# TensorE's order in three attentions: the values of two units one behind the other, the scores of two units one behind the other

## The chip, the cores and the metric

The kernel runs on one core of a Trainium2 chip. The metric is the device time of one execution in microseconds (us). Before the change three runs gave 1866.55, 1867.26 and 1868.49 us; their median, 1867.26 us, is what the prediction is compared with. All rows of a profile come from one more execution of the same kernel, which took 1867.66 us and has a span of 1865.9 us.

## The reference, cut to what matters

Two transformer blocks run one after the other on 512 tokens of width 1024, in float32. Three mixers hold five attentions, each with 512 queries and causal in blocks of 128 queries (one more mask selects 128 keys per query in the last of them):

```python
# moba (8 heads): s = q k^T * scale + bias;        p = softmax(s);  o = p v
# diff (4 pairs): p = softmax(q1 k1^T) - lam * softmax(q2 k2^T);    o = rms_norm(p v)
# fox  (8 heads): s = q k^T * scale + c_q - c_k;   p = softmax(s);  o = p v
# stick-breaking (8 heads): a = product of sigmoids along the keys; o = a v
# dsa  (8 heads): s = q k^T, only the 128 best keys of each query;  o = softmax(s) v
h = h + concat(attention_1, attention_2) @ w_out
```

Around the mixers stand RMS norms, a gated feed-forward part and matrix products with large weights, which take most of the time and which the change does not touch.

## The kernel before, in words

The program is written by hand, engine by engine: each engine has its own list of instructions in the order of the code, and waits on semaphores (counters) for the others. Nothing is reordered by a scheduler.

The big products split each float32 operand into a high and a low part and do three products per tile (lines 426 to 428). The weights come in slabs of 2048 columns: SyncE loads one, ScalarE (ACT) makes the high part, VectorE (DVE) the low part.

An attention is cut into units. A unit is one block of 128 queries of one pair of heads (two "lanes"). The four blocks of a pair see 128, 256, 384 and 512 keys, so this document calls the units of a pair, in order, the 128, the 256, the 384 and the 512 unit. The moba attention has 16 units, diff and fox 16 each and run as one list of 32, stick-breaking and dsa 16 each and run as one list of 32. Unit k passes through these steps:

- scores (TensorE, line 602): q times k for both lanes into one or two banks of PSUM. In the parts of the second and third mixer where other matrix products run between the units, all units share one pair of banks, and scores wait (semaphore `taken`) until the unit before has been read out of them; elsewhere there are two pairs, used in turn.
- taken (DVE, line 1493): adds the mask, writes into a ring of four units, and finds the row's limit; for stick-breaking ACT does this step (line 1026).
- exps (ACT, line 1017): the exponentials of both lanes, with their sum.
- factors (DVE, lines 1507 to 1518): divides by the sum; for stick-breaking a product along the keys (line 1501).
- turn (TensorE, line 621): transposes the blocks of 128 columns into PSUM, one bank for each lane. It waits for factors (`pr`), and for the banks: the unit before must have been moved out of them (`pt`).
- move (ACT, line 1037): copies the transposed unit to SBUF, into one of two places.
- values (TensorE, line 650): the transposed unit times v. It waits for move (`pt`).

Every engine runs a loop over i and handles different units in one turn of it, so that units overlap. TensorE's turn i before the change: scores of unit i+3, then (in the second mixer, for i below 24, and at the start of the third) two or three "fillers", that is parts of the next weight slab's product, then turn of unit i, then values of unit i-1. ACT's turn i: exps of unit i+3, then move of unit i, then the head's output where a pair is complete (line 1083). DVE's turn i: taken of unit i+3, factors of unit i+2, and after these other work of the stage: the convolution's steps beside moba (line 1436), the slabs and the evacuation of the fillers' banks in the second mixer (lines 1448, 1455 and 1239), the search for the largest scores beside stick-breaking (lines 1728 and 1740). ACT's and DVE's order stands in their own `attend` functions.

Of the kernel before, what the change touches and what calls it, by code (L numbers as in the profile page):

```python
# [25 lines left out]
ACT = mybir.ActivationFunctionType  # L26
# [3 lines left out]
P = 128  # L30
# [110 lines left out]
AHEAD = 3  # L141
# [53 lines left out]
def build(nc, weights, vectors, x_in, positions, bias_rows, buckets, uk, uv,  # L195
# [4 lines left out]
    with ctx:  # L200
        def sb(name, shape, dt=F32):
            return ctx.enter_context(nc.sbuf_tensor(name, shape, dt))
# [9 lines left out]
        tmp = sb("tmp", [P, 6, S])  # L212
# [12 lines left out]
        def col(name, i=0):  # L225
            return vec[:, COL[name] + i:COL[name] + i + 1]
# [29 lines left out]
        ps = ctx.enter_context(nc.psum_tensor("ps", [P, 8, 512], F32))  # L256
        BX, BT, BO = 3, 4, 6
# [8 lines left out]
        def lane_rows(lane):  # L266
            return slice(HD * lane, HD * lane + HD)
# [19 lines left out]
        def lanes_of(u):  # L287
            return (0,) if u.kind == "diff" else (0, 1)

        sem = {name: ctx.enter_context(nc.semaphore("s_" + name)) for name in SEMS}  # L290
# [116 lines left out]
        def _(pe):  # L407
            def wait(name, value):
                pe.wait_ge(sem[name], value)
# [214 lines left out]
            def values(u):  # L624
                wait("pt", 2 * u.n + 2)
                if u.first and u.group >= 2:
                    wait("oev", u.group - 1)
                if u.t == 2 and u.first and u.p % 2 == 0:
                    j = {"diff": (6, 7), "fox": (10, 13)}[u.kind][u.p // 2]
                    wait("qkv", QKV["in2"] + j)  # L630
                if u.kind == "diff" and u.m == 0:
                    wait("rtok", 1)
                    wait("cq_ev", 1)
                if u.kind == "sb" and u.m == 0:
                    wait("dv", 5)
                    wait("k_ev", 4)
                q = slice(u.qt * P, (u.qt + 1) * P)
                for b in range(u.qt + 1):
                    for lane in lanes_of(u):
                        h = 2 * u.p + lane  # L640
                        p = PT[u.t][:, (2 * u.n + lane) % 4, b * P:(b + 1) * P]
                        if u.kind == "diff":
                            vv, dst = v2[:, b, 512 + u.p * P:512 + (u.p + 1) * P], ps[:, BO + u.group % 2, q]
                        else:
                            if u.kind == "sb" and b < u.qt:
                                vv = v_steps[b][:, h * HD:(h + 1) * HD]
                            else:
                                vv = (v4 if u.kind == "dsa" else V[u.t])[:, b, h * HD:(h + 1) * HD]
                            dst = ps[lane_rows(lane), BO + u.group % 2, q]
                        m = pe.matmul(dst, vv, p, start=b == 0, stop=b == u.qt)  # L650
                m.then_inc(sem["pv"], 1)
# [21 lines left out]
            def filler(name, j, step):  # L673

                n = BASE[name] + j
                if step == 0:
                    wait("wlo", n + 1)
                    wait("qkv", QKV[name] + (j if name == "in2" else j - 1))
                if name == "in3" or j not in TOKENS:
                    last = feature_major(n % 2, 2, a_hi, a_lo, step, 1, step == 0, step == DC - 1, at=step)  # L680
                else:
                    t, dst = step // 2, ps[:, 2 + step // 4, (step // 2 % 2) * 256:(step // 2 % 2) * 256 + 256]
                    for k in range(step % 2 * 4, step % 2 * 4 + 4):
                        c = k * 256
                        ah, al = a_hi[:, k, t * P:(t + 1) * P], a_lo[:, k, t * P:(t + 1) * P]
                        pe.matmul(dst, ah, w_hi[:, n % 2, c:c + 256], start=k == 0, stop=False)  # L686
                        pe.matmul(dst, ah, w_lo[:, n % 2, c:c + 256], start=False, stop=False)
                        last = pe.matmul(dst, al, w_hi[:, n % 2, c:c + 256], start=False, stop=k == DC - 1)
                if step == 7:
                    last.then_inc(sem["slab"], 1)  # L690

            def attend(run, steps={}):
                n, kind = len(run), run[0].kind
                for i in range(-AHEAD, n + 4):
                    if i + AHEAD < n:
                        scores(run[i + AHEAD])
                    for j, step in steps.get(i, ()):
                        filler(f"in{run[0].t}", j, step)
                    if 0 <= i < n:
                        turn(run[i])  # L700
                    if 1 <= i <= n:
                        values(run[i - 1])
                    if 0 <= i - 3 < n and run[i - 3].last and run[i - 3].kind == "diff":
                        h = run[i - 3].p
                        wait("df_sq", h + 1)
                        if i < n and run[i].kind != "diff":
                            wait("pt", 2 * run[i].n + 2)
                        if h:
                            wait("df_ln", h)
                        pe.matmul(ps[:, BT + 1, :], ones, tmp[:, 0, :], start=True, stop=True  # L710
                                  ).then_inc(sem["df_sum"], 1)
# [119 lines left out]
        def _(act):  # L831
            A = nc.scalar

            def wait(name, value):
                act.wait_ge(sem[name], value)
# [219 lines left out]
            def attend(run, filled={}, spare=lambda i: None):  # L1055
                n, kind = len(run), run[0].kind
                ends = {i: u for i, u in enumerate(run) if u.last}
                for i in range(-AHEAD, n + 6):
                    a = i + AHEAD
                    if a < n:  # L1060
                        if run[a].kind == "sb":
                            sticks(run[a])
                        else:
                            if run[a] is runs_of(3)[1][0]:
                                act.preload_act_table_set("natural_log_exp_and_others")
                            exps(run[a])
                    norms = {k: ends[i - k] for k in (2, 4) if i - k in ends and ends[i - k].kind == "diff"}
                    if 4 in norms:
                        u = norms[4]
                        wait("df_sum", u.p + 1)  # L1070
                        A.activation(tmp[:, 0, :], ps[:, BT + 1, :], ACT.Ln, bias=col("eps"),
                                     scale=1.0 / P).then_inc(sem["df_ln"], 1)
                    if 0 <= i < n:
                        move(run[i])
                    if i in filled:
                        split(BASE["in2"] + filled[i] + 2)
                    spare(i)
                    u = evicted(run, i)
                    if u is not None:
                        if u.kind == "fox" and u.p == 0:  # L1080
                            wait("slab", BASE["in2"] + 13)
                        wait("pv", u.n + 1)
                        A.copy(a_hi[:, out_chunk(u), :], ps[:, BO + u.group % 2, :]).then_inc(sem["ahi"], 1)
                    if 2 in norms:
                        u = norms[2]
                        wait("pv", u.n + 1)
                        if u.p:
                            wait("oev", u.group)
                        A.activation(tmp[:, 0, :], ps[:, BO + u.group % 2, :], ACT.Square
                                     ).then_inc(sem["df_sq"], 1)  # L1090
                    if 4 in norms:
                        u = norms[4]
                        wait("df_ln", u.p + 1)
                        A.activation(tmp[:, 0, :], tmp[:, 0, :], ACT.Exp, scale=-0.5).then_inc(sem["df_root"], 1)
                    if filled and i in LATER:
                        u = ends[4 * LATER[i] + 3]
                        wait("oev", u.group + 1)
                        A.copy(a_hi[:, 4 + u.p, :], qk2[:, 8 + u.p, :]).then_inc(sem["ahi"], 1)
# [20 lines left out]
            for j in range(10):  # L1119
                n, o = BASE["in1"] + j, PAIR["in1"] + j  # L1120
# [9 lines left out]
                if j >= 4:  # L1130
                    wait("slab", n + 1)
                    bank = ps[:, 2 * (o % 2):2 * (o % 2) + 2, :]
                    if j < 8:
                        A.activation(qk1[:, 2 * (j - 4):2 * (j - 4) + 2, :], bank, ACT.Copy,
                                     scale=SCALE if j < 6 else 1.0).then_inc(sem["qkv"], 1)
# [13 lines left out]
            for c in range(4):  # L1149
                wait("ln_dve", 5 + c)  # L1150
                A.activation(tmp[:, c, :], cacc[:, c, :], ACT.Silu, bias=col("ln_b", c),
                             scale=col("ln_g", c)).then_inc(sem["ln_act"], 1)
# [831 lines left out]
```

## Time and profile before

| what | value |
|---|---|
| median of three runs | 1867.26 us |
| the profiled execution, its span | 1867.66 us, 1865.9 us |
| TensorE busy | 1798.7 us, 96% of the span |
| VectorE, ScalarE, GpSimd busy | 1103.9, 745.1, 132.0 us |
| TensorE's share of the chain that ended last | 89% |
| moba, 135.2 to 185.5 us | TensorE busy 37.98 of 50.30 us |
| diff and the first half of fox, 665.8 to 740 us and on to about 798 us | fillers between the units |
| stick-breaking, 1365 to 1400 us | TensorE busy 31.21 of 35.00 us |
| dsa, 1412 to 1452 us | TensorE busy 33.12 of 40.00 us |

TensorE is the engine that bounds the kernel as a whole, but the attentions that have no fillers leave it waiting for others. The table gives shares of stages for that reason.

### The profile page before, as it was taken

The page shows a single profiled execution, that of the slowest core. Times are in us where ns is not written, and L with a number is a line of the kernel's source. Part 1 is how long each engine was busy: PE and PEld are TensorE (multiplying, and loading weights), DVE is VectorE, ACT ScalarE, POOL GpSimd, SP SyncE. Part 2 cuts the span into 40 slices and gives each one's busy share as a digit, 9 for nine tenths or more (in the row PEclk, how much of TensorE's full clock was granted, in tenths as well). Part 3 has the DMA queues.
Part 4 walks back from the last instruction along what each step waited for, and adds up shares of the span by engine and source line. Part 5 has one row for each costly group of instructions (what it writes and reads, how often), then busy time and mean ns, then how long its engine had stood idle before and what let it go on. Part 6 is the DMA issues. An engine that isn't in the chain of part 4 may idle for free.

```text
span 1865.9 us, 23444 instructions
## 1 busy us (share of the span) xinstructions
PE 1798.7 (96%) x8882; PEld 1450.9 (78%) x8882; DVE 1103.9 (59%) x1652; ACT 745.1 (40%) x1061; POOL 132.0 (7%) x123
## 2 busy tenths in 40 slices
PE   5997999999999999989999999999997999999998
PEld 4884788888887777768888888887854788888887
DVE  6999454444333676554766763347997366776423
ACT  4226543333323235444444442223256344444321
POOL 0100100000011110631000000100000100000000
PEclk9999999999999999989999999999999999999999
DMA  4420132232232521202332232333310132232231
GB/s 158 158 91 24 45 113 90 90 104 99 90 113 91 167 71 46 68 23 91 98 105 90 90 112 92 113 111 97 109 46 1 46 113 90 90 109 93 91 113 68
DMA packets 27495, 168.27 MB, mean 90 GB/s; under 512 B 3451, under 2 KB 5627, under 8 KB 8353
## 3 DMA queue, kind: packets, MB, share of 16 engines
q1 hardware_dynamic: 23840, 158.24, 24.9%
q0 software_dynamic: 1920, 6.42, 1.2%
q10 hardware_dynamic: 1664, 2.62, 0.5%
q8 instruction: 50, 0.82, 0.2%
q14 instruction: 21, 0.17, 0.0%
HBM read 163.04 MB, written 2.13 MB: 89 GB/s over the span
## 4 chain that ended last, share of the span: by engine, by line
PE 89%; DVE 6%; ACT 2%; issue 1%; DMA 0%; SPq 0%; DVEq 0%; ACTq 0%
PE ps L426 26%; PE ps L428 26%; PE ps L427 26%; PE ps L621 2%; PE ps L650 1%; PE ps L602 1%; DVE ring L1501 1%; ACT ring L1017 1%; PE ps L439 1%; PE ps L441 1%; PE ps L440 1%; DVE ring L1493 1%; DVE w_lo L1239 1%; DVE score L1728 1%; PE ps L686 0%
## 5 line engine op out<-in xcount | busy, mean ns | idle before, releaser
L426 PE MATMUL ps<-a_hi,w_hi 128*128 128x512 f32 x1616 | 635.1, 393 | 9.5 <-DVE a_lo L1245 3.8
L428 PE MATMUL ps<-a_hi,w_lo 128*128 128x512 f32 x1616 | 629.5, 390 | 0.0
L427 PE MATMUL ps<-a_lo,w_hi 128*128 128x512 f32 x1616 | 629.5, 390 | 0.0
L426 PEld LDWEIGHTS ps<-a_hi,w_hi 128*128 128x128 f32 x1616 | 303.7, 188 | 84.6 <-issue 16.2
L427 PEld LDWEIGHTS ps<-a_lo,w_hi 128*128 128x128 f32 x1616 | 303.7, 188 | 63.6 <-issue 1.4
L428 PEld LDWEIGHTS ps<-a_hi,w_lo 128*128 128x128 f32 x1616 | 303.6, 188 | 63.8
L1239 DVE TENSOR_TENSOR w_lo<-raw,w_hi 128x2048 fp32r<-128x2048 f32 x82 | 192.6, 2349 | 222.4 <-ACT w_hi L844 222.4
L844 ACT CAST w_hi<-raw 128x2048 fp32r<-128x2048 f32 x82 | 156.1, 1904 | 312.7 <-PE ps L428 272.8
L426 PE MATMUL ps<-h_hi,w_hi 128*128 128x512 f32 x516 | 200.7, 389 | 0.0
L427 PE MATMUL ps<-h_lo,w_hi 128*128 128x512 f32 x516 | 200.7, 389 | 0.0
L428 PE MATMUL ps<-h_hi,w_lo 128*128 128x512 f32 x516 | 200.7, 389 | 0.0
L1353 DVE TENSOR_TENSOR tmp<-ps,tmp 128x512 f32<-128x512 f32 x66 | 45.6, 692 | 175.0 <-PE ps L428 158.1
L1404 DVE SCALAR_TENSOR_TENSOR tmp<-tmp,vec 128x510 f32<-128x510 f32 (+1 forms) x176 | 120.0, 745 | 0.0
L1393 DVE TENSOR_TENSOR w_lo<-raw,w_hi 128x2048 fp32r<-128x2048 f32 x44 | 100.9, 2292 | 21.8 <-ACT w_hi L994 19.8
L427 PEld LDWEIGHTS ps<-h_lo,w_hi 128*128 128x128 f32 x516 | 96.8, 188 | 20.2
L426 PEld LDWEIGHTS ps<-h_hi,w_hi 128*128 128x128 f32 x516 | 96.8, 188 | 20.1
L428 PEld LDWEIGHTS ps<-h_hi,w_lo 128*128 128x128 f32 x516 | 96.8, 188 | 20.1
L994 ACT CAST w_hi<-raw 128x2048 fp32r<-128x2048 f32 x44 | 84.2, 1914 | 47.0 <-PE ps L428 46.9
L1017 ACT ACTIVATE ring<-ring,stat 128x128 f32<-128x128 f32 (+3 forms) x128 | 70.9, 556 | 69.3 <-DVE stat L1493 69.2
L1007 ACT ACTIVATE tmp<-tmp 128x512 f32<-128x512 f32 x44 | 27.8, 632 | 157.6 <-DVE tmp L1404 157.6
L352 POOL TENSOR_TENSOR tmp<-tmp 128x512 f32<-128x512 f32 x28 | 36.9, 1316 | 733.1 <-ACT tmp L857 731.4
L621 PE MATMUL ps<-sq_f,ring 128*128 128x128 f32 x360 | 60.9, 298 | 27.7 <-ACT pT L1037 22.9
(241 smaller groups left out, 2012.1 us busy)
## 6 DMA issues: line engine op xcount, KB each, us to landing
raw<-weights_dram SPq DMA_DIRECT2D x148, 1024.0 KB, 4.8
bias_t<-bias_rows_scratch POOLq DMA_DIRECT2D x8, 256.0 KB, 4.8
ncb<-decay_rows_scratch POOLq DMA_DIRECT2D x8, 256.0 KB, 5.2
xT<-x_in_dram ACTq DMA_DIRECT2D x4, 256.0 KB, 5.7
xT<-x_in_dram SPq DMA_DIRECT2D x4, 256.0 KB, 8.9
ring<-qk ACTq DMA_DIRECT2D x32, 32.0 KB
out_dram<-xT SPq DMA_DIRECT2D x4, 256.0 KB, 2.1
v<-pT POOLq DMA_DIRECT2D x1, 1016.0 KB, 6.6
```

The costliest lines, as they stand in the source:

```text
L352: nc.gpsimd.tensor_tensor(tmp[:, 3, :], tmp[:, 0, :] if c == 1 else tmp[:, 3, :], tmp[:, c % 2, :], ALU.add).then_inc(sem["acc"], 1)
L426: pe.matmul(dst, wh, hi[:, k0 + k, :], start=start and k == 0, stop=False)
L427: pe.matmul(dst, wh, lo[:, k0 + k, :], start=False, stop=False)
L428: last = pe.matmul(dst, wl, hi[:, k0 + k, :], start=False, stop=stop and k == nk - 1)
L621: m = pe.transpose(ps[:, BT + lane, b * P:(b + 1) * P], e[:, b * P:(b + 1) * P], ident)
L844: A.copy(w_hi[:, n % 2, :], raw[:, n % 2, :]).then_inc(sem["whi"], 1)
L994: A.copy(w_hi[:, n % 2, :], raw[:, n % 2, :]).then_inc(sem["whi"], 1)
L1017: A.activation(e, e, ACT.Exp, bias=stat[:, slot, 0:1], scale=-1.0, accum_out=stat[:, slot, 1:2]).then_inc(sem["ex"], 1)
L1239: Vv.tensor_tensor(w_lo[:, n % 2, :], raw[:, n % 2, :], w_hi[:, n % 2, :].bitcast(F32), ALU.subtract).then_inc(sem["wlo"], 1)
L1353: Vv.tensor_tensor(tmp[:, first, :], ps[:, bank + first, :], tmp[:, 5, :], ALU.mult).then_inc(sem["evg"], 1)
L1393: Vv.tensor_tensor(w_lo[:, n % 2, :], raw[:, n % 2, :], w_hi[:, n % 2, :].bitcast(F32), ALU.subtract).then_inc(sem["wlo"], 1)
L1404: step = Vv.scalar_tensor_tensor(out=to, in0=tmp[:, g, 0:S - lag], scalar=w, in1=to, op0=ALU.mult, op1=ALU.add)
```

## The change

TensorE's loop over i now tells even from odd turns. In an even turn it does the scores of unit i+3 first, then fillers, the turn of unit i, and the values of the two units i-2 and i-1. In an odd turn it does the fillers, the turn of unit i, and then the scores of unit i+3. So the scores of unit i+3 of an odd turn and those of the even turn behind it stand one behind the other (units 0 and 1, 2 and 3, and so on), and so do the values of two units. On ACT one instruction moves: the logarithm of the diff attention's norm stands ahead of the exps of its turn instead of behind. Nothing is added or taken away, on any engine.

```diff
             def attend(run, steps={}):
                 n, kind = len(run), run[0].kind
                 for i in range(-AHEAD, n + 4):
-                    if i + AHEAD < n:
+                    even = i % 2 == 0
+                    if even and i + AHEAD < n:
                         scores(run[i + AHEAD])
                     for j, step in steps.get(i, ()):
                         filler(f"in{run[0].t}", j, step)
                     if 0 <= i < n:
                         turn(run[i])
-                    if 1 <= i <= n:
-                        values(run[i - 1])
+                    if even:
+                        for k in (i - 2, i - 1):
+                            if 0 <= k < n:
+                                values(run[k])
+                    elif i + AHEAD < n:
+                        scores(run[i + AHEAD])
...
                 for i in range(-AHEAD, n + 6):
                     a = i + AHEAD
+                    norms = {k: ends[i - k] for k in (2, 4) if i - k in ends and ends[i - k].kind == "diff"}
+                    if 4 in norms:
+                        u = norms[4]
+                        wait("df_sum", u.p + 1)
+                        A.activation(tmp[:, 0, :], ps[:, BT + 1, :], ACT.Ln, bias=col("eps"),
+                                     scale=1.0 / P).then_inc(sem["df_ln"], 1)
                     if a < n:
                         if run[a].kind == "sb":
                             sticks(run[a])
...
-                    norms = {k: ends[i - k] for k in (2, 4) if i - k in ends and ends[i - k].kind == "diff"}
-                    if 4 in norms:
-                        u = norms[4]
-                        wait("df_sum", u.p + 1)
-                        A.activation(tmp[:, 0, :], ps[:, BT + 1, :], ACT.Ln, bias=col("eps"),
-                                     scale=1.0 / P).then_inc(sem["df_ln"], 1)
                     if 0 <= i < n:
                         move(run[i])
```

TensorE's order in the middle of the moba attention, before. L602 are scores (their width tells the unit), L621 transposes of a turn, L650 values:

```order
L602 MATMUL ps<-qk 128x128 x2
L621 MATMUL ps<-sq_f,ring 128x128 x4
L650 MATMUL ps<-pT,v 64x128 x2
L602 MATMUL ps<-qk 128x256 x2
L621 MATMUL ps<-sq_f,ring 128x128 x6
L650 MATMUL ps<-pT,v 64x128 x4
L602 MATMUL ps<-qk 128x384 x2
```

The same place now:

```order
L602 MATMUL ps<-qk 128x128 x2
L602 MATMUL ps<-qk 128x256 x2
L621 MATMUL ps<-sq_f,ring 128x128 x6
L650 MATMUL ps<-pT,v 64x128 x6
L621 MATMUL ps<-sq_f,ring 128x128 x8
L602 MATMUL ps<-qk 128x384 x2
L602 MATMUL ps<-qk 128x512 x2
```

The turn of four transposes (a 256 unit) that stood between the scores of the 128 and the 256 unit now stands ahead of both, and so do the values. Behind the scores of the 128 unit there is only one group of scores before the next turn; before there were a turn, values and a group of scores.

TensorE's order in the diff attention with its fillers (L426 to L428), with the semaphores waited for, before:

```order
L621 MATMUL ps<-sq_f,ring 128x128 [waits s_pt,s_pr]
L621 MATMUL ps<-sq_f,ring 128x128
L650 MATMUL ps<-pT,v 128x128 [waits s_oev,s_pt]
L602 MATMUL ps<-qk 128x256 [waits s_taken]
L602 MATMUL ps<-qk 128x256
L426 MATMUL ps<-a_hi,w_hi 128x512
```

And now:

```order
L621 MATMUL ps<-sq_f,ring 128x128 [waits s_pt,s_pr]
L621 MATMUL ps<-sq_f,ring 128x128
L602 MATMUL ps<-qk 128x128 [waits s_rope,s_taken]
L602 MATMUL ps<-qk 128x128
L602 MATMUL ps<-qk 128x256 [waits s_taken]
L602 MATMUL ps<-qk 128x256
L426 MATMUL ps<-a_hi,w_hi 128x512
```

The scores of the 256 unit wait on `taken` directly behind those of the 128 unit, which write the same two banks; before, two fillers, a turn and values stood between the two.

## Rows read from the trace of the kernel before

**Rows 1.** Waits of TensorE: who waited for whom: us in total, times, longest.

```profile
PE ps L621 <- ACT pT L1037: 22.9, 20, 4.1
```

**Rows 2.** Windows: stretch, length, busy us (and count) per engine, TensorE's clock, DMA.

```profile
135.20:185.50 50.30, 37.98 (x306) 23.62 (x304) 45.98 (x141) 35.01 (x102) 0.00 (x0) 0.93 0.06 22
665.80:740.00 74.20, 71.80 (x448) 56.95 (x447) 49.46 (x126) 34.94 (x88) 4.84 (x6) 1.00 0.17 58
1365.00:1400.00 35.00, 31.21 (x276) 18.77 (x272) 34.65 (x71) 22.75 (x56) 0.00 (x0) 1.00 0.09 31
1412.00:1452.00 40.00, 33.12 (x308) 21.37 (x304) 25.95 (x99) 28.78 (x90) 0.00 (x0) 1.00 0.00 1
```

**Rows 3.** Timeline of TensorE in dsa: start, length, what [idle before it].

```profile
1423.99 0.49 PE L602 MATMUL ps<-qk 64*128 64x128 f32 x4
...
1434.11 0.49 PE L602 MATMUL ps<-qk 64*128 64x128 f32 x4
1435.46 0.63 PE L621 MATMUL ps<-sq_f,ring 128*128 128x128 f32 x4 [0.86 <-ACT pT L1037]
...
1436.38 0.70 PE L602 MATMUL ps<-qk 64*128 64x256 f32 x4
1437.02 0.87 PE L621 MATMUL ps<-sq_f,ring 128*128 128x128 f32 x6
1437.82 0.66 PE L650 MATMUL ps<-pT,v 128*64 128x128 f32 x8
1438.41 0.92 PE L602 MATMUL ps<-qk 64*128 64x384 f32 x4
1439.96 1.06 PE L621 MATMUL ps<-sq_f,ring 128*128 128x128 f32 x8 [0.64 <-ACT pT L1037]
1440.96 0.88 PE L650 MATMUL ps<-pT,v 128*64 128x128 f32 x12
1441.77 1.13 PE L602 MATMUL ps<-qk 64*128 64x512 f32 x4
```

**Rows 4.** Timeline of DVE and ACT in the same stretch.

```profile
1435.00 0.28 DVE L1493 CUSTOM_DVE_ANT_0 ring<-ps,selm 128x128 f32<-128x128 f32 x1
...
1435.37 0.41 ACT L1017 ACTIVATE ring<-ring,stat 128x128 f32<-128x128 f32 x1
...
1436.15 0.63 ACT L1037 COPY pT<-ps 128x256 f32<-128x256 f32 x2
...
1436.67 0.60 ACT L1083 CAST a_hi<-ps 128x512 fp32r<-128x512 f32 x1
...
1437.30 0.69 DVE L1556 TENSOR_TENSOR a_lo<-ps,a_hi 128x512 fp32r<-128x512 f32 x1 [0.80 <-ACT a_hi L1083]
...
1439.37 0.83 ACT L1037 COPY pT<-ps 128x384 f32<-128x384 f32 x2
...
1440.10 0.62 ACT L1017 ACTIVATE ring<-ring,stat 128x384 f32<-128x384 f32 x1
...
1441.30 1.06 ACT L1037 COPY pT<-ps 128x512 f32<-128x512 f32 x2
```

**Rows 5.** Timeline with fillers: first filler behind the scores, end of line 1493's second lane.

```profile
702.30 0.47 PE L426 MATMUL ps<-a_hi,w_hi 128*128 128x512 f32 x1
...
702.89 0.08 DVE L1493 DVE_READ_ACCUMULATOR2_ANT stat<- 128x1 f32 x1
...
711.71 0.50 PE L426 MATMUL ps<-a_hi,w_hi 128*128 128x512 f32 x1
...
712.88 0.08 DVE L1493 DVE_READ_ACCUMULATOR2_ANT stat<- 128x1 f32 x1
```

**Rows 6.** Timeline of DVE: the last fillers' banks are emptied.

```profile
796.78 1.23 DVE L1455 TENSOR_TENSOR v<-ps,small 128x1024 f32<-128x1024 f32 x1 [1.18 <-PE ps L688]
```

**Rows 7.** Windows in the last part of fox.

```profile
813.50:817.00 3.50, 1.59 (x18) 1.06 (x18) 2.61 (x8) 2.13 (x5) 0.00 (x0) 1.00 0.00 0
817.00:823.80 6.80, 6.30 (x32) 4.68 (x34) 3.07 (x7) 4.45 (x13) 0.00 (x0) 0.50 0.01 2
```

## Prediction

> **What bounds the kernel now.** I read the page first: TensorE is busy for 96% of the span, so outside the attentions every TensorE instruction counts, and the change touches none of those. Then TensorE's waits, longest first: behind the wait for the first data, the largest is the turn (line 621) waiting for ACT's move, 22.9 us in 20 waits [rows 1]. So the turn is where the attentions are held, and the turn's release must be followed. Third, windows for each attention [rows 2]: with fillers (665.8 to 740 us) TensorE is busy for 71.80 of 74.20 us, so there it is the bound. In moba (37.98 of 50.30) and dsa (33.12 of 40.00) it waits for a loop through other engines; in moba DVE is nearly full as well (45.98 of 50.30). In stick-breaking DVE is the bound, 34.65 of 35.00 us. Last, the timelines of TensorE, DVE and ACT in dsa [rows 3, 4], to see the loop link by link.
>
> The loop: ACT does the exps of unit i+3 ahead of the move of unit i, and neither is reordered. So the turn of unit i+1 cannot start before scores of i+3, taken, exps and move of i are through. Before, TensorE has a turn, values and the next scores to do in that time. A group of four units takes 10.12 us (scores of the 128 unit at 1423.99 and at 1434.11), and TensorE waits in it only 0.86 and 0.64 us for the move [rows 3].
>
> **The change, part by part.** No instruction is added. What moves is how much TensorE has between the scores of a unit and the turn that hangs on them. For the first unit of a pair (128 or 384) that is now only the second unit's scores.
>
> *Attentions without fillers.* Durations from rows 3 and 4. From one start to the next, scores take 0.64 us at 256 keys (1436.38 to 1437.02), so 0.43, 0.86 and 1.07 at 128, 384 and 512 by the step of 0.21 in their lengths. A turn takes 0.80 (384) and 1.00 (512), and by the same step 0.4 and 0.6 for the small ones. Values take 0.59 for 8 matmuls and 0.81 for 12, so 0.15 for the group and 0.055 each. From taken to the first exp it is 0.37 at 128, the exps of a 128 unit take 0.78 (1435.37 to 1436.15) and of a 384 unit 1.20 (1440.10 to 1441.30); 256 and 512 lie at 1.0 and 1.4. From the copy's start to the turn it is 0.59 at 384 (1439.37 to 1439.96), and 0.1 less or more per step. From scores to taken I take 0.15, an estimate between 0.03 (ACT's output to DVE's a_lo) and 0.4 (DVE late, 1434.60 to 1435.00).
>
> Pair 128/256, from the 128 unit's scores: scores end 0.49, taken starts 0.64, exps 1.0 to 1.8, then the copy, and the turn of the 384 unit at 2.3. TensorE was done with both scores at 1.07: it waits 1.2. Turn and two groups of values (0.80 + 0.81) last to 3.9. Meanwhile ACT copies (0.63) to 2.4 and does the last pair's output (0.60) to 3.0, DVE's a_lo (0.69) ends at 3.75, and only behind it comes taken of the 256 unit. Its exps run from 4.2 to 5.2, and the turn of the 512 unit starts at 5.8 after a wait of 1.9 and ends at 6.8.
>
> Pair 384/512: scores end 0.92, taken 1.07, exps 1.7 to 2.9, copy of 512, turn of the 128 unit at 3.6; both scores were done at 1.93, a wait of 1.7. Turn and values (0.4 + 0.81 + 0.9) last to 5.7; ACT's copies, the exps of 512 and the copy of 128 release the next turn at 5.75, which ends at 6.35.
>
> Together 13.15 us against 10.12: 3.0 us more per four units. Dsa has seven such pairs behind its first, which stands in a wait that both versions have: 3.5 groups, +10.6. Moba has three groups behind a start that waits anyway: +9.1. That its DVE is almost full speaks against any of it being absorbed. Bounds, from the handover of 0.03 to 0.4 in each of two chains per pair: 2.5 to 4 us a group.
>
> *With fillers.* 13 pairs share one pair of banks, so the second scores wait until DVE has read out the first. Before, a filler starts in that place: at 702.30 behind a 128 unit and at 711.71 behind a 384 unit; DVE's last read ends at 702.97 and 712.96 [rows 5]. With 0.1 for the wake-up the waits are 0.77 and 1.35 us. Seven pairs of the first and six of the second kind: 13.5 us. The turns don't wait here, since a filler of two steps stands between. Something comes back: one entry into scores and one into values less per pair. An entry is worth 0.15 us for values (above) and 0.2 for turns (1.00 less eight times 0.10): 0.3 a pair, 3.9 in all. The rest is +9.6.
>
> The Trainium skill, TensorEngine Tiling (Array Packing), section Overview, Key Properties, says that changing the tiling mode drains TensorE, and scores (64 rows), turns and values (64 columns) are three modes. The 0.15 to 0.2 us agree with it. By this rule alone the change would pay; that is a rival below.
>
> *The passage out of the fillers.* Unit 27 is the first to use the second pair of banks and waits until the last filler's banks are empty. Before, DVE empties them at 796.78 for 1.23 us [rows 6]. Now DVE does taken and factors of unit 26 first, whose scores TensorE gives only one turn later: about 0.15 + 1.1 + 1.2 + 1.23 behind these scores, 3.4 us as TensorE's wait (0 if DVE's other work is earlier, 3.9 if later). The rest of fox, two pairs, is in part bound by GpSimd's masks and its own waits: +2 (-2 to +5).
>
> *Stick-breaking.* DVE sets the pace and keeps its two units of lead. At its start the scores of units 0 and 2 now stand behind fillers, and DVE runs dry once: +2 (0 to 4).
>
> *The clock.* From 813.5 to 817 TensorE was busy for 1.59 of 3.5 us, and the next 6.8 us show a granted clock of 0.50, the 1.2 GHz level [rows 7]. In the new pair 128/256 the stretch from 2.3 to 5.8 is as thin: 1.6 of 3.5. At half speed the pair behind it goes from 6.35 to about 8.4. There are six such places (three in dsa, two in moba, one in fox); I charge half of them, +6 (0 to +24, if the clock stays low through most of both stages).
>
> *ACT's logarithm* moves ahead of the exps. It waits for a sum that TensorE does at the end of the turn before, and the fillers cover the exps behind it: 0 (up to 0.7 for each of four if they did not).
>
> Sum: 10.6 + 9.1 + 9.6 + 3.4 + 2 + 2 + 6 = 42.7 us. On the profiled execution's 1867.66 us that is 1910.4; it lies 0.4 above the median, so 1910.
>
> **The rivals.** First, the clock: each thin stretch is followed by half speed and the slower TensorE doesn't make up for it. For it: rows 7. Against: dsa's 33.12 of 40.00 ran at 1.00 [rows 2]. 36.7 + 24 gives 1928. Second, the turns outside the fillers are covered: ACT and DVE are far enough ahead that only the scores' wait of the filled stage stays, 9.6 and the 3.4: 1880. Against it stands the 0.86 us that the turn waits today with more work ahead of it. Third, the other side: the change is faster, since TensorE enters 2 groups less for each of 40 pairs, at 0.15: 12 us, 1855. It decides from the point where the move is through before both scores are done, so 1.07 us behind the start of the pair 128/256; the rows give 2.3. By the skill's rule on the drain it would be the result wherever TensorE never waits. Fourth, the waits of today, 22.9 us [rows 1], only change their place, and nothing moves: 1867.
>
> **How the numbers follow.** Forecast 0.62, the clock 0.2, turns covered 0.12, faster 0.03, no change 0.03. The low end takes 2.5 us a group (16), 9.6, no clock and no cost at fox's end: 1888, a little above the second rival, which I leave out in half. The high end takes the first rival with 2 us on top: 1930. A measurement of this kernel can tell about 0.2%, 4 us; faster 0.03, same 0.03, slower 0.94.
>
> **What would show it.** In the new profile: the turn's wait for ACT's move should go from 22.9 to 50 us or more, with waits near 1.2, 1.7 and 1.9 us in a pattern of four units; four units of dsa should take 13 us; scores should wait for DVE's line 1493 some 13 times, 0.8 and 1.4 us; the matmul count stays. I would be wrong if the scores' wait is there but dsa keeps its 10 us, if DVE turns out late at the first scores of a pair, so that the waits with fillers are twice as long, or if most of the loss stands at a clock of 0.50.

## The result, and the profile after

The changed kernel takes 1907.26 us (median of four runs, 1905.27 to 1911.25), the kernel before 1867.29 us beside it. The ratio is 1.0218, with a 95% interval of 1.0204 to 1.0232: slower by 40 us, where the forecast said 1910. The profiled execution took 1911.25 us (span 1909.4), 43.5 us more span than the one before.

A ledger by stages first. Each stage ends with the last values (line 650) of its attention; moba starts with its first scores (line 602). The times are read from TensorE's timeline.

| us of the profiled execution | before | after | difference |
|---|---|---|---|
| up to moba's first scores | 135.3 | 136.9 | +1.6 (no instruction moved here; the other kernels of this case have 135.5 to 137.3) |
| moba | 50.3 | 61.5 | +11.2 |
| to the end of the second attention (diff, fox, fillers) | 639.8 | 657.6 | +17.7 |
| to the end of the third (stick-breaking, dsa) | 625.5 | 638.5 | +13.0 |
| rest | 414.9 | 414.9 | 0 |

Five lines were added ahead of most of the code, so ACT's move is line 1042 now (1037 before), the exps 1022, DVE's taken 1498, its factors 1512 to 1523, and its line 1455, which empties the fillers' banks, 1460. TensorE's waits after (who waits for whom: us in total, times, longest), the answer to [rows 1]:

```profile
PE ps L621 <- ACT pT L1042: 43.7, 43, 4.9
...
PE ps L602 <- DVE stat L1498: 12.9, 14, 1.2
PE ps L621 <- DVE ring L1517: 7.5, 6, 1.3
...
PE ps L602 <- DVE v L1460: 3.2, 1, 3.2
...
PE ps L426 <- DVE v L1460: 2.8, 1, 2.8
```

The turn's wait for the move has about doubled, and a new group stands under it: scores that wait for DVE's taken, 14 times. The windows of the stages, the answer to [rows 2] (stretch, length, busy us per engine, clock): moba, the first fillers, and three groups of four units in dsa.

```profile
136.90:198.40 61.50, 41.33 (x306) 28.23 (x305) 46.23 (x141) 35.12 (x102) 0.00 (x0) 0.83 0.06 18
683.20:757.40 74.20, 64.01 (x381) 49.97 (x380) 41.68 (x111) 28.23 (x76) 4.79 (x6) 0.98 0.17 58
...
1449.98:1489.22 39.24, 24.43 (x229) 16.63 (x228) 22.71 (x90) 23.20 (x76) 0.00 (x0) 1.00 0.01 1
```

With fillers TensorE was full before (71.80 of 74.20 us) and now has 10 us of gaps in a window of the same length. In dsa it is busy for 62% of the stretch, 83% before. The clock column is 1.00 in dsa, but 0.83 in moba, where it was 0.93.

One group of four units in dsa (TensorE's timeline), to be laid beside [rows 3]. `x8` in a line of scores are two units one behind the other.

```profile
1463.06 0.93 PE L602 MATMUL ps<-qk 64*128 64x128 f32 x8
1465.29 0.85 PE L621 MATMUL ps<-sq_f,ring 128*128 128x128 f32 x6 [1.30 <-DVE ring L1517]
1466.07 0.88 PE L650 MATMUL ps<-pT,v 128*64 128x128 f32 x12
1468.60 1.07 PE L621 MATMUL ps<-sq_f,ring 128*128 128x128 f32 x8 [1.66 <-ACT pT L1042]
1469.60 1.77 PE L602 MATMUL ps<-qk 64*128 64x384 f32 x8
1473.16 0.30 PE L621 MATMUL ps<-sq_f,ring 128*128 128x128 f32 x1 [1.79 <-ACT pT L1042]
...
1473.87 1.75 PE L650 MATMUL ps<-pT,v 128*64 128x128 f32 x28
1475.55 0.66 PE L621 MATMUL ps<-sq_f,ring 128*128 128x128 f32 x4
1476.14 0.93 PE L602 MATMUL ps<-qk 64*128 64x128 f32 x8
```

The group takes 13.08 us (1463.06 to 1476.14) where it took 10.12, with three waits of 1.30, 1.66 and 1.79. ACT in the same group, to be laid beside [rows 4]:

```profile
1464.02 0.40 ACT L1022 ACTIVATE ring<-ring,stat 128x128 f32<-128x128 f32 x1 [1.86 <-DVE stat L1498]
...
1464.80 0.62 ACT L1042 COPY pT<-ps 128x256 f32<-128x256 f32 x2
...
1467.01 0.51 ACT L1022 ACTIVATE ring<-ring,stat 128x256 f32<-128x256 f32 x1 [1.10 <-DVE stat L1498]
...
1468.00 0.83 ACT L1042 COPY pT<-ps 128x384 f32<-128x384 f32 x2
```

Each move (COPY) stands behind exps that have just waited for DVE, while its own unit was transposed long before: the 256 unit's turn (four transposes, the last ahead of the scores at 1463.06) was through by 1463.2, and its copy starts at 1464.80. DVE in the same stretch:

```profile
1460.73 0.75 DVE L1517 TENSOR_SCALAR ring<-ring,stat 128x384 f32<-128x384 f32 x2
...
1464.31 0.88 DVE L1517 TENSOR_SCALAR ring<-ring,stat 128x512 f32<-128x512 f32 x2
1465.94 0.69 DVE L1561 TENSOR_TENSOR a_lo<-ps,a_hi 128x512 fp32r<-128x512 f32 x1 [0.75 <-ACT a_hi L1088]
1466.55 0.41 DVE L1498 CUSTOM_DVE_ANT_0 ring<-ps,selm 128x256 f32<-128x256 f32 x1
```

This corrects a name. The first wait (1.30) is put down to DVE's factors, line 1517. But the line that ended just before, 1464.31 to 1465.19, has tiles of 512 keys, and the turn at 1465.29 is of the 384 unit (6 transposes), whose factors were through at 1461.48. What came in time to release it is the move at 1464.80. Five of the six waits under line 1517 are such turns of a 384 unit (1.30 to 1.32 us each, three in dsa and two in moba), so these 6.6 us belong to the move too, and with them the turn's wait is 50 us.

The filled stage, to be laid beside [rows 5]; TensorE, and the read of DVE that ends the wait:

```profile
713.99 0.92 PE L602 MATMUL ps<-qk 64*128 64x384 f32 x4
716.15 1.13 PE L602 MATMUL ps<-qk 64*128 64x512 f32 x4 [1.24 <-DVE stat L1498]
```

```profile
716.01 0.08 DVE L1498 DVE_READ_ACCUMULATOR2_ANT stat<- 128x1 f32 x1
```

The scores of the 512 unit start 0.06 us behind DVE's last read of the 384 unit. Such a pair waits 1.24 us, a pair 128/256 some 0.7 us; 13 pairs together 12.7 us.

### The profile page after: what moved, and what is told of

Its sections match the earlier page's. It is cut to its first block, busy times and chain, and to the rows that moved or that the text cites. A ratio compares the mean times of both kernels' runs of the same rounds, so it can differ in the third digit from the quotient of the medians.

```text
span 1909.4 us, 23444 instructions
## 1 busy us (share of the span) xinstructions
PE 1800.5 (94%) x8882; PEld 1458.5 (76%) x8882; DVE 1103.9 (58%) x1652; ACT 743.5 (39%) x1061; POOL 131.5 (7%) x123
## 4 chain that ended last, share of the span: by engine, by line
PE 51%; DVE 3%; ACT 2%; issue 1%; DVEq 0%; ACTq 0%
PE ps L426 16%; PE ps L427 16%; PE ps L428 16%; DVE ring L1506 1%; ACT ring L1022 1%; PE ps L621 1%; PE ps L650 1%; ACT pT L1042 1%; DVE score L1733 0%; PE ps L440 0%; PE ps L441 0%; PE ps L439 0%; DVE max L1745 0%; PE ps L794 0%; PE ps L602 0%
## 5 line engine op out<-in xcount | busy, mean ns | idle before, releaser
L426 PE MATMUL ps<-a_hi,w_hi 128*128 128x512 f32 x1616 | 637.5, 395 | 11.4 <-DVE a_lo L1250 3.8
L428 PE MATMUL ps<-a_hi,w_lo 128*128 128x512 f32 x1616 | 630.7, 390 | 0.0
L426 PEld LDWEIGHTS ps<-a_hi,w_hi 128*128 128x128 f32 x1616 | 304.4, 188 | 85.5 <-issue 17.0
L428 PEld LDWEIGHTS ps<-a_hi,w_lo 128*128 128x128 f32 x1616 | 304.5, 188 | 64.0
L426 PE MATMUL ps<-h_hi,w_hi 128*128 128x512 f32 x516 | 200.7, 389 | 0.0
L428 PE MATMUL ps<-h_hi,w_lo 128*128 128x512 f32 x516 | 200.7, 389 | 0.0
L621 PE MATMUL ps<-sq_f,ring 128*128 128x128 f32 x360 | 62.2, 298 | 53.4 <-ACT pT L1042 43.7
L428 PEld LDWEIGHTS ps<-h_hi,w_lo 128*128 128x128 f32 x516 | 96.9, 188 | 20.3
L426 PEld LDWEIGHTS ps<-h_hi,w_hi 128*128 128x128 f32 x516 | 96.9, 188 | 19.9
L621 PEld LDWEIGHTS ps<-sq_f,ring 128*128 128x128 f32 x360 | 44.1, 151 | 78.2 <-DVE ring L1517 50.4
```

Source lines behind the costliest of these rows:

```text
L426: pe.matmul(dst, wh, hi[:, k0 + k, :], start=start and k == 0, stop=False)
L428: last = pe.matmul(dst, wl, hi[:, k0 + k, :], start=False, stop=stop and k == nk - 1)
L621: m = pe.transpose(ps[:, BT + lane, b * P:(b + 1) * P], e[:, b * P:(b + 1) * P], ident)
```

## Experiments

Each kernel was timed beside the kernel before, on the same chip, and the ratio is to the times of that pairing (the kernel before took 1866.8 to 1867.3 us in them). The time of a stage in their profiles, as in the ledger above (us):

| kernel | time, us | ratio [95%] | moba | second | third |
|---|---|---|---|---|---|
| before | 1867.3 | 1 | 50.3 | 639.8 | 625.5 |
| changed | 1907.3 | 1.0218 [1.0204, 1.0232] | 61.5 | 657.6 | 638.5 |
| 1, values paired alone | 1866.25 | 0.9994 [0.9984, 1.0004] | 51.1 | 637.4 | 624.7 |
| 2, scores paired alone | 1925.44 | 1.0316 [1.0299, 1.0333] | 65.7 | 663.4 | 643.4 |
| 3, changed, move first | 1873.55 | 1.0037 [1.0025, 1.0050] | 48.5 | 652.5 | 618.6 |
| 4, before, move first | 1854.72 | 0.9935 [0.9919, 0.9952] | 48.0 | 635.8 | 615.9 |
| 5, changed, filler between | 1913.65 | 1.0246 [1.0228, 1.0265] | 60.0 | 660.4 | 641.0 |
| 6, logarithm alone | 1867.97 | 1.0004 [0.9995, 1.0014] | 50.8 | 638.8 | 624.8 |
| 7, kernel 4 with values paired | 1855.05 | 0.9934 [0.9917, 0.9952] | 48.5 | 636.6 | 616.2 |
| 8, second attention as before | 1890.51 | 1.0130 [1.0112, 1.0149] | 59.9 | 638.9 | 637.0 |
| 9, kernel 5, banks emptied first | 1899.96 | 1.0176 [1.0160, 1.0191] | 60.0 | 644.8 | 642.5 |
| 10, kernel 4, third in pairs | 1854.85 | 0.9936 [0.9922, 0.9949] | 49.4 | 635.7 | 616.4 |

**1 and 2: which half of the change costs.** The kernel before with the values in pairs, and the changed kernel with single values.

```diff
 # 1, from the kernel before
-                    if 1 <= i <= n:
-                        values(run[i - 1])
+                    if i % 2 == 0:
+                        for k in (i - 2, i - 1):
+                            if 0 <= k < n:
+                                values(run[k])
 # 2, from the changed kernel
-                    if even:
-                        for k in (i - 2, i - 1):
-                            if 0 <= k < n:
-                                values(run[k])
-                    elif i + AHEAD < n:
+                    if 1 <= i <= n:
+                        values(run[i - 1])
+                    if not even and i + AHEAD < n:
                         scores(run[i + AHEAD])
```

> The kernel before with only the values of two units one behind the other; the scores stay in every turn of the loop, and ACT's order is that of before. Theory (the loss comes from the scores alone, which now stand directly ahead of the turn that hangs on them): no loss, about 1859 us (1852 to 1866): the waits of the turn of the 256 and 512 units for the move, 0.86 and 0.64 us in four units of dsa, now lie behind two groups of values, and one entry into values less per pair saves 0.1 to 0.15 us. Rival (late values hold up the copies, two places for transposed units being too few): slower than before, 1875 to 1890.

> The changed kernel with only the scores of two units one behind the other; the values of one unit in every turn, as before. Theory: at least the whole loss, about 1916 us (1908 to 1924): one group of values now stands behind the second turn of each pair, on the path to the next scores, so four units of dsa take about 14.3 us instead of 13.1, and the scores wait for DVE with fillers as in the changed kernel. Rival (both moves are needed, each costs half): about 1885.

The whole loss is in the pairs of scores: 58 us alone. The values in pairs give 18 us back beside them and nothing (-1 us, inside the interval) without them. Both kernels were slower than expected, by 7 and by 9 us, just outside the ranges given. Kernel 1's waits show where part of the time saved went:

```profile
PE ps L621 <- ACT pT L1039: 23.0, 28, 4.3
...
PE ps L621 <- DVE ring L1514: 6.0, 8, 1.3
```

The move's row is the same as before [rows 1], and 3.8 us have come under line 1514 (2.2 us in all before): where the turn waits, TensorE's saved time becomes waiting.

Why single values cost 18 us beside paired scores has only an argued reason: they stand between an odd turn's turn and its scores, so the loop from turn to scores is longer by them. Kernel 2's two whole groups in dsa that start at 1459.87 and 1474.81 take 14.9 and 15.5 us, about 2 more. But the clock is a rival here, since each of them holds a stretch at a granted clock of 0.50, as this window of kernel 2 shows for the first:

```profile
1466.83:1470.24 3.41, 3.41 (x18) 1.55 (x12) 0.94 (x3) 0.34 (x1) 0.00 (x0) 0.50 0.00 0
```

All such stretches ahead of the last microseconds add up to 68 us in kernel 2 and 41 us in the changed kernel. How much of the 18 us is the longer loop and how much the clock is not separated.

**3 and 4: is the turn held by the place of the move?** ACT does the move of unit i ahead of the exps of unit i+3 (not in stick-breaking), in the changed kernel and in the kernel before (there with the logarithm moved too).

```diff
+                    if 0 <= i < n and not (a < n and run[a].kind == "sb"):
+                        move(run[i])
                     if a < n:
...
                             exps(run[a])
-                    if 0 <= i < n:
+                    if 0 <= i < n and a < n and run[a].kind == "sb":
                         move(run[i])
```

> The changed kernel, and on ACT the move of unit i stands ahead of the exps of unit i+3 (not for stick-breaking's units). Theory (the turn waits because the move stands behind exps that hang on the scores just issued): the waits of the turn for the move, 43.7 us in 43 waits, fall below 15, four units of dsa go from 13.1 to 9.5 to 10.5 us, about 1885 us (1878 to 1893); what stays is the stage with fillers. Rival 1 (DVE is late, since taken of the second unit stands behind the output's low part): the wait only goes to another step, 1900 to 1908. Rival 2 (the clock holds the loss): 1900 or more, with as many stretches at 0.50.

> The kernel before, and on ACT the logarithm and the move of unit i stand ahead of the exps of unit i+3 (not for stick-breaking's units). Theory: the turn's waits for the move, 22.9 us in 20, go for the most part: 1.5 us in each of four groups of dsa, half of that in moba, whose DVE is almost full, and some in the last part of fox: about 1858 us (1850 to 1866). Rival: other waits take their place (the exps come later, and factors with them): 1867, no change.

Yes. With one edit on ACT, 34 of the 40 us go, and nothing on TensorE was changed. The kernel is 11 us faster than expected, below the range given. The stretches at a clock of 0.50 ahead of the last microseconds fall with it, from 41 to 20 us, so part of the gain is clock. A group in dsa with the move first (kernel 3, TensorE, rows as above):

```profile
1424.49 0.93 PE L602 MATMUL ps<-qk 64*128 64x128 f32 x8
1425.40 0.85 PE L621 MATMUL ps<-sq_f,ring 128*128 128x128 f32 x6
1426.17 0.88 PE L650 MATMUL ps<-pT,v 128*64 128x128 f32 x12
1427.31 1.06 PE L621 MATMUL ps<-sq_f,ring 128*128 128x128 f32 x8 [0.26 <-ACT pT L1042]
1428.30 1.77 PE L602 MATMUL ps<-qk 64*128 64x384 f32 x8
1430.01 0.44 PE L621 MATMUL ps<-sq_f,ring 128*128 128x128 f32 x2
1430.38 1.75 PE L650 MATMUL ps<-pT,v 128*64 128x128 f32 x28
1432.06 0.66 PE L621 MATMUL ps<-sq_f,ring 128*128 128x128 f32 x4
1432.64 0.93 PE L602 MATMUL ps<-qk 64*128 64x128 f32 x8
```

8.15 us instead of 13.08, and one wait of 0.26 is left of three. The first, which the profile of the changed kernel put down to DVE's factors, went with the move, as it should if the name was wrong. Moba and the third attention are faster than before; the second keeps 12.7 us of its loss, and kernel 3's waits say why: the scores there don't hang on ACT (taken is line 1500 in this kernel).

```profile
PE ps L621 <- ACT pT L1042: 16.7, 31, 3.0
...
PE ps L602 <- DVE stat L1500: 14.0, 15, 1.2
```

Kernel 4 beats both kernels: 12.4 us under the kernel before beside it, within the range expected. There the turn's wait for the move is 7.5 us:

```profile
PE ps L621 <- ACT pT L1037: 7.5, 13, 2.0
```

**5 and 9: what the second attention waits for.** In kernel 5 the fillers stand ahead of an even turn's scores, so that something stands between the two scores of a pair. In kernel 9 DVE also empties the fillers' banks ahead of taken and factors.

```diff
 # 5, TensorE
-                    if even and i + AHEAD < n:
-                        scores(run[i + AHEAD])
                     for j, step in steps.get(i, ()):
                         filler(f"in{run[0].t}", j, step)
+                    if even and i + AHEAD < n:
+                        scores(run[i + AHEAD])
 # 9, DVE as well
+                    if i - 1 in filled:
+                        split(BASE["in2"] + filled[i - 1] + 2)
+                    if i in filled:
+                        filled_slab(filled[i])
                     if a < n and run[a].kind != "sb":
...
                         taken(run[a])
...
-                    if i - 1 in filled:
-                        split(BASE["in2"] + filled[i - 1] + 2)
-                    if i in filled:
-                        filled_slab(filled[i])
```

> The changed kernel, but in an even turn the filler's products are issued ahead of that turn's scores, so that something stands between the two scores of a pair wherever a turn has a filler. Theory (in the filled stage the second scores of a pair arrive before VectorE has emptied the bank): the 13 waits of the scores for the mask step, 12.7 us in the changed kernel's trace, go, and some 2.6 us come back as entries into the scores' group (13 times 0.2 us): 1907.3 - 12.7 + 2.6 = 1897 us (1893 to 1901), with under 3 us of such waits left. Rival (VectorE's rate sets the stage, so that the wait only moves to the fillers' banks or the turns): the sum of TensorE's waits on VectorE stays over 12 us, 1904 us or more.

> The changed kernel with the filler's products ahead of the even turn's scores (as in the run that gave 1913.7 us), and on VectorE the move that empties the fillers' two banks ahead of the mask step and factors of the same turn, not behind them. Theory (the time of the filled stage is set by the order of VectorE's queue, in which the emptying stands behind a mask step that waits for scores which TensorE now issues late): the six waits of 2.2 us or so at the slabs' changes and most of the 4.0 us at turn 0 go, 10 + 2.5 us, so 1913.7 - 12.5 = 1901 us (1898 to 1905), and no new wait takes their place. Rival (VectorE has no room in these turns; whatever it does last is what TensorE waits for): the waits come back on the mask step, 1909 us or more.

Kernel 5 fell to the rival: none of the 13 waits of scores for taken is left, and the kernel is 6 us slower still. Its waits between 676 and 880 us, in part:

```profile
PE ps L426 <- DVE v L1460: 6.2, 2, 4.0
PE ps L426 <- DVE qk L1453: 4.0, 2, 2.2
PE ps L686 <- DVE qk L1453: 3.9, 2, 2.2
```

They have moved to the fillers, at turn 0 (4.0 us) and at each change of slab: 14.1 us for the 12.7 that are gone. What makes the kernel slower still is not waiting: over the three stages TensorE's time without work is 77.4 us (79.9 in the changed kernel), and its busy time is 6.2 us longer. The cause of that stays open; the stretches at a clock of 0.50 are longer, 51 us against 41. DVE's timeline at one of the waits shows the queue:

```profile
717.04 0.69 DVE L1498 CUSTOM_DVE_ANT_0 ring<-ps,causal 128x512 f32<-128x512 f32 x1 [1.85 <-PE ps L602]
...
719.59 1.22 DVE L1453 SCALAR_TENSOR_TENSOR qk<-ps,tmp 128x1024 f32<-128x1024 f32 x1
```

and TensorE's:

```profile
717.00 1.73 PE L650 MATMUL ps<-pT,v 128*128 128x128 f32 x14
720.95 0.47 PE L426 MATMUL ps<-a_hi,w_hi 128*128 128x512 f32 x1 [2.23 <-DVE qk L1453]
```

DVE stood still for 1.85 us, waiting for scores that TensorE now issues late, and the emptying of the banks (line 1453, a slab's other form of line 1460) is queued behind taken and factors of those scores. It isn't DVE's rate but its order, and kernel 9 tells the two apart: with the emptying first, those six waits went but for 1.2 us, the scores' wait of 3.2 us in the passage to unit 27 went too, and none came back on the scores. Waits between 664 and 870 us:

```profile
PE ps L621 <- ACT pT L1042: 10.3, 10, 2.9
...
PE ps L602 <- DVE stat L1498: 0.2, 1, 0.2
```

The second attention fell from 660.4 to 644.8 us, and 12.8 of the change's 17.7 us there are gone, as expected. Most of the 5 us that are left stand at its end, where the turn waits for the move as in dsa (10.3 us in the row above; 3.6 us in the same part of the kernel before).

**6: the logarithm** on ACT, moved alone in the kernel before; the diff is the ACT part of the change.

> The kernel before, with ScalarE's Ln ahead of the exps and nothing else changed. Theory: the Ln was put at nothing, 1867.2 us (1865 to 1869). Rival (the Ln's place holds ScalarE's queue or speeds the norm of the differential heads): off by 2 us or more to either side. That would say that a part of the changed kernel's 40 us is ScalarE's.

Nothing, as it was put.

**8: do the losses add?** The changed kernel with the old order in the second attention.

```diff
-            attend(UNITS[2], STEPS)
+            attend(UNITS[2], STEPS, pair=False)
```

Left out of this cut are the lines in `attend` that with `pair=False` give the order of before.

> The changed kernel, with the second attention (the filled stage, fox and differential heads) in the order of before and the first and third in the new order. Theory (the stages' losses add, each paid where it arises): the second attention's 17.7 us go, 1907.3 - 17.7 = 1889.6 us (1887 to 1892), and the first and third keep theirs (moba 61.5 us, third 638.5 us). Rival (the stages lean on one another, by the clock or by what one leaves unfinished for the next): 1894 us or more, or 1885 or less, with a stage of unchanged order that has moved by over 3 us.

They do: 16.8 us less, against 17.7 in the ledger, and moba and the third keep their times within 1.6 us.

**7 and 10: can the pairs pay once the move is early?** Kernel 4 with the diff of kernel 1; and kernel 4 with TensorE's new order in the third attention, from turn 0 on.

> The kernel before with Ln and the move ahead of the exps (as in the run that gave 1854.7 us), and the values of two units one behind the other, the scores single. Theory (with the move early, nothing holds the turns, so fewer entries into the values' group are a pure gain, as in the values-paired run's second attention, 2.5 us, and third, 0.8 us): 1854.7 - 3.3 = 1851.4 us (1849 to 1854). Rival (the values one turn later hold the turns' and the outputs' buffers, and the gain is eaten as it was with the values alone): 1854.7 us or more.

> The kernel before with Ln and move ahead of the exps (1854.7 us), and in the third attention alone TensorE's new order from turn 0 on, the entry turns as before. Theory (once the move is early, the pairs in the groups of four units save entries and lose nothing: 8.2 against 8.5 us a group in the two runs with the early move, 3.5 groups; the third attention's loss at its start, 4 us, came from the fillers ahead of the scores in its entry turns and isn't taken along): 1854.7 - 1.2 = 1853.5 us (1851.5 to 1855). Rival (the pair's passage in and out of the stage, or the stick-breaking units behind it, costs as much as the groups save or more): 1855 us or more.

Not measurably. Both are level with kernel 4 (1855.05 and 1854.85 against 1854.72 us), where 1851.4 and 1853.5 were expected: kernel 7 lies above its range, kernel 10 inside it. The work does shrink: in kernel 10 the groups are shorter (8.15 and 8.33 us against 8.53), and TensorE's busy time in the third attention falls from 607.9 to 605.5 us. But its time without work there grows from 8.0 to 10.8 us, so what is saved becomes waiting.

## Why the prediction was right, and where it was not

*The groups of four units.* The step that bears the forecast held: 13.08 us measured against 13.15, and the waits of 1.2, 1.9 and 1.7 came as 1.30, 1.66 and 1.79. From the end of stick-breaking's last scan on DVE to the last values dsa takes 56.2 us instead of 45.4: 10.8 us for 10.6. Its reason, the move behind the exps, is shown by kernel 3, which changes only that and takes the waits away. The turn's 50 us, with the misnamed row, are the "50 us or more" that were to be seen.

*Moba* took 11.2 us against 9.1. By the two windows, TensorE's time without work grew by 7.9 us (12.3 to 20.2), with waits near dsa's in its later groups (1.32, 1.65 and 1.80 us in the last). The other 3.4 us are longer busy time, for which the clock, below, is the only cause seen.

*The filled stage.* 13 waits with 12.7 us against 13.5 were right in count, size and cause. The passage to unit 27 was put at 3.4 us and is 3.2:

```profile
828.32 2.08 PE L602 MATMUL ps<-qk 64*128 64x512 f32 x4 [3.22 <-DVE v L1460]
```

One wait was missed. At turn 0 there are no values yet between the last filler of a slab and the first of the next, and DVE's emptying of the banks has gone behind taken of the late scores, as at unit 27:

```profile
700.28 0.47 PE L426 MATMUL ps<-a_hi,w_hi 128*128 128x512 f32 x1 [2.81 <-DVE v L1460]
```

0.9 us were waited in this place before, so the missed term is 1.9 us. In the whole stage TensorE's time without work grew by 18.9 us (10.9 to 29.8): 12.0 for the scores (0.7 us of such waits stood there before), 3.2, 1.9 and 0.9 at fox's end, for which 2 was put, are 18.0 of it. Its busy time fell by 1.2 us. So the terms 9.6 + 3.4 + 2 = 15.0 stand against 17.7, and what they lack is the wait at turn 0 and most of the 3.9 us counted as given back (the entries, below). The step's wider picture was too simple as well. Its sentence that the second scores wait for DVE is true, but kernel 5 shows that the wait can't be had back by only putting something between: the same late scores then hold DVE's queue, and the fillers wait. What the stage loses is set by how late TensorE gives DVE the first scores of a pair and by what stands behind them in DVE's queue.

*The clock.* The term of 6 us was put in the wrong places. I charged half of six thin stretches, three of them in dsa. In this profile none of dsa's steady groups came to the lower level; moba has four stretches of it instead of one. Two stretches of moba, the one ahead of each (thin, at full clock), and one as thin in dsa that had no such sequel:

```profile
165.00:168.50 3.50, 1.36 (x18) 1.09 (x17) 3.46 (x11) 1.83 (x6) 0.00 (x0) 0.99 0.00 0
...
168.50:171.90 3.40, 3.40 (x14) 1.96 (x12) 0.71 (x4) 0.00 (x0) 0.00 (x0) 0.50 0.00 0
...
185.50:188.90 3.40, 1.59 (x9) 0.47 (x5) 2.80 (x9) 2.23 (x6) 0.00 (x0) 1.00 0.00 0
...
188.90:192.30 3.40, 3.23 (x29) 3.03 (x29) 3.33 (x12) 1.98 (x7) 0.00 (x0) 0.51 0.00 0
...
1470.20:1473.70 3.50, 1.53 (x8) 0.44 (x6) 3.02 (x12) 2.46 (x7) 0.00 (x0) 1.00 0.00 0
```

The stretches at 0.50 (1.2 GHz) ahead of the last microseconds add up to 23.8 us before and 40.8 us after, with TensorE busy for 22.4 and 35.1 us of them. At most half of the 12.8 us of work more was lost, 6.4 us. That is a bound and not a measured loss, but it leaves the rival with 24 us no ground. Reading the end of [rows 7] over to every pair was too simple: in dsa a stretch as thin by the same measure stayed at 2.4 GHz. Dsa is not free of it either. Kernels 5 and 9 have the same code there, and each shows 3.41 us at a granted clock of 0.50 in dsa's last group (from 1488.56 and from 1474.77 us).

*Stick-breaking's start* was put at 2 us, with DVE running dry once. Counted from the second attention's last values, DVE's last scan ends 2.2 us later than before (582.3 and 580.1 us), and DVE stood still once, ahead of the first 384 unit's scan, where it did not before:

```profile
1396.31 1.81 DVE L1506 TENSOR_TENSOR_SCAN ring<-ring 128x384 f32<-128x384 f32 x2 [2.15 <-ACT ring L1031]
```

*The entries.* The price of 0.15 us holds where nothing waits: a group of dsa without any wait takes 8.53 us in kernel 4 and 8.23 in kernel 7, with two entries less. (Kernel 3's 8.15, with four less, has a wait of 0.26 in it.) What failed is the credit of 3.9 us in the filled stage. With the values in pairs alone, kernel 1, four groups of units among the fillers take 76.7 us where they took 76.6 (682.81 to 759.41 us of the kernel before), so these entries gave nothing back there; why is open. The Trainium skill, TensorEngine Tiling (Array Packing), section Tiling Modes, Key Properties, says that a change of tiling mode drains TensorE. The 0.15 us agree in sign; that the drain is their cause is not shown. The rival that went faster by 12 us has no support in any run: in kernels 7 and 10 the entries saved became waits.

*The number.* That 1910 came so near has luck in it. In the filled stage 2.7 us were missing, three places in dsa were charged 3 us of clock that were not lost there, and the profiled execution, whose rows fit the terms, is 4 us above the median. The low end of the range was also added up wrongly: with the two terms named, 1867 + 16 + 9.6 is 1893 and not 1888.

## What to carry to other kernels

Before bringing like work together on one engine, follow what each piece releases on the others: the sooner scores of the second unit were worth nothing, because the late scores of the first held ACT's queue, and behind them the move for which TensorE waited. An instruction that is ready should not stand in an in-order queue behind one that still waits: one such swap on ACT gave 12.4 us, more than any order of TensorE tried here. And a wait taken away by an interposed job may come back one link further on in the queue that caused it, so look at that engine's order first.

## What was not expected

The releaser named in a wait can be one of the same line for another unit: five waits of 1.3 us under DVE's line 1517 went away when only ACT's move was put earlier, and the tile sizes (512 keys named, 384 waited for) would have told it at once. The granted clock fell in moba behind stretches in which TensorE was busy for 1.36 and 1.59 us of 3.5 and 3.4, and not in dsa behind 1.53 of 3.5. The stretches were cut by hand, and another cut gives other busy times; what tells these places apart is left open.
